# The first weight part at the head of SyncE's queue, the scale vector on ScalarE's, and a shorter warm-up of TensorE

## The chip, the cores and the metric

The program runs on the 8 cores of one Trainium2 chip, each with its own 512 tokens. The time of a run is the device time of its slowest core, in microseconds (us). A core has TensorE (PE in the rows, its weight loads PEld), VectorE (DVE), ScalarE (ACT), GpSimd (POOL) and SyncE (SP). SP and ACT each issue DMA transfers from a queue of their own; the transfers then run on the core's 16 DMA engines.

## The reference

One decoder layer over x (4096 tokens, width 1024), all in float32:

```python
h = rms_norm(x, pre_g)            # x * rsqrt(mean(x*x) + eps) * pre_g
proj = h @ w_in                   # 1024 x 2816, split into u, v, z_a, q, k, v_b, z_b
y_a = spatial_gating(gelu(u), gelu(v), ...) * silu(z_a)     # 128 x 128 mixing inside chunks
y_b = sliding_window_attention(q, k, v_b, sinks, rel_bias) * silu(z_b)
y = concatenate([y_a, y_b]) @ w_out
out = x + rms_norm(y, post_g)
```

`pre_g`, 1024 numbers, is the input's scale vector. It scales the rows of x turned on its side, and so it is needed before the first product of the projection.

## The kernel before

Every float32 operand of a large product is split into a high part (rounded to the type `F32R`) and a low part (what is left), and three products are made: high by high, high by low, low by high. x comes turned, in 8 tiles (`k` = 0 to 7) of 128 rows by 640 tokens: the core's 512 (`own`) and 128 of the block before (`halo`). The 768 columns of q, k and v of `w_in` come in 8 matching tiles `wq_raw`; the tiles of `k` = 0 and 1 (`EARLY`) come in three parts of 256 columns each (`PARTS`).

The order on every engine is written out by hand. The start of the program, which the change touches, is this:

- POOL sets `ones` (L536). PE waits for it and makes 11 products of 512 columns with it into a bank that nothing reads yet (`warm_up`, L657 to L662).
- SP issues, in this order: the scale vector `gain` (L463, 4 KB, one piece of 32 bytes for each of 128 partitions), the three parts of `wq_raw` of `k` = 0 (L469, 128 KB each), x tile 1 (L466, 320 KB), three parts of `k` = 1, x tile 2 and so on, all without a wait (L463 to L477).
- ACT issues x tile 0 (L1143, 320 KB), computes one element on `ones`, ahead of which its function table is loaded (L1146), waits for `gain` and for x tile 0, and makes the high part of the 512 own tokens (`split_qkv`, L942; the copy is L940). Then it makes the high parts of weight parts 1 and 2.
- DVE waits for the first weight part and makes its high part (L1290) and its low part (L1280), then the low part of x tile 0 for the own tokens (`x_lo`, L1284), and goes on with weight part 1 (`split_first`).
- PE's first product (`project_early`, L697) waits for `xt_hi_set` and `early_hi_set[0][0]`: for ACT's copy of x and for DVE's copy of weight part 0. Products 3 and 4 want the low weights, products 5 and 6 the low part of x.

After that PE goes through the rest of q, k, v (L717, L720), four groups of the projection (L653) with the attention between them, and the output product (L869). Then ACT, DVE and SP finish the last rows of the output.

Of the kernel before, what the change touches and what calls it, by code (L numbers as in the profile page):

```python
# [17 lines left out]
P = 128  # L18
# [10 lines left out]
def build(nc, x_t, x_rows, halo_mask, pre_g, w_in, ln_g, ln_b, w_spatial, b_spatial, sinks, rel_bias, w_out,  # L29
          post_g, bucket_onehot, identity, out):  # L30
    KT, _, TOKENS = x_t.shape
    SLOTS, _, D = x_rows.shape
    OWN = SLOTS - 1
    AW = ln_g.shape[1]
# [17 lines left out]
    with ctx:  # L52
        def sb(stack, name, shape, dt=F32):
            return stack.enter_context(nc.sbuf_tensor(name, shape, dt))
# [22 lines left out]
        gain = sb(ctx, "gain", [P, KT])  # L77
# [114 lines left out]
        ones = sb(over, "ones", [P, P], F32R)  # L192
# [33 lines left out]
        proj_b = ctx.enter_context(nc.psum_tensor("proj_b", [P, HALF], F32))  # L226
# [13 lines left out]
        def sem(name):  # L240
            return ctx.enter_context(nc.semaphore(name))

        gain_in, ident_in, consts_in, onehot_in, rel_in, sinks_in, ws_in, bias_out, bias_in, halo_in = (sem(s) for s in (
            "gain_in", "ident_in", "consts_in", "onehot_in", "rel_in", "sinks_in", "ws_in", "bias_out", "bias_in", "halo_in"))
# [208 lines left out]
        def _(sp):  # L453
# [6 lines left out]
                sp.dma_start(ring_part(ring_raw, g, i, 1),  # L460
                             GROUPS[g][:, 2 * pair:2 * pair + 2, :]).then_inc(ring_in[slot_of(g)][pair], 16)

            sp.dma_start(gain[:, :], pre_g).then_inc(gain_in, 16)  # L463
            for k in range(KT):
                if k:
                    sp.dma_start(xt_raw[:, 1, k, :], x_tiles[k]).then_inc(xt_in[k], 16)  # L466
# [178 lines left out]
        def _(pe):  # L645
# [11 lines left out]
            def warm_up():  # L657

                pe.wait_ge(ones_set, 1)
                for _ in range(11):  # L660
                    pe.matmul(proj_b[:, :], ones[:, :], ones[:, :].unsqueeze(1).to_broadcast([P, 4, P]),  # L661
                              start=True, stop=True)  # L662

            def sum_rel():

                pe.wait_ge(rel_parts_set, 2)
                pe.matmul(proj_b[:, 0:P], rel_wide[:, :], onehot_r[:, :], start=True, stop=True).then_inc(rel_summed, 1)
# [260 lines left out]
            at(118, turn_y, 1)  # L928

            warm_up()  # L930
            project_qkv()
            for g in (VA, U, ZB, ZA):
# [5 lines left out]
        def _(act):  # L938
            def copy(target, source, scale=1.0):
                return act.activation(target, source, ACTF.Copy, scale=scale)  # L940
# [195 lines left out]
            def split_v(pair):  # L1136
# [3 lines left out]
                act.wait_ge(scored, 2 * OWN)  # L1140
                copy(v_hi[:, two, :], v_act[:, two, :]).then_inc(v_hi_set, 1)

            act.dma_start(xt_raw[:, 1, 0, :], x_tiles[0]).then_inc(xt_in[0], 16)  # L1143

            act.wait_ge(ones_set, 1)
# [671 lines left out]
```

## Time and profile before

| | us |
|---|---|
| three runs | 201.73, 222.1, 222.23 (median 222.1) |
| profiled execution: its own time | 201.43 |
| its span on the slowest core (core 2) | 199.6 |
| spans of the eight cores | 198.5 to 199.6 |
| TensorE busy on core 2 | 192.7 (97%) |

The span runs from a core's first to its last instruction. Starts and durations in the rows are in us from the start of the span of the core that the group names; means of one instruction are in ns. A bracket at the end of a row gives the idle time of the engine before it and what ended it. TensorE's ends are modelled: a row of several products lasts until the last has drained, so the spacing of the starts tells more than the durations.

### The profile page before, as it was taken

The numbers are of one execution on the slowest core, as the hardware profiler recorded it, in microseconds if no ns is written. First come the engines' busy times: TensorE is split into PE (matmuls) and PEld (weight loads), VectorE is DVE, ScalarE is ACT, GpSimd is POOL, SyncE is SP. The second block draws the span as 40 slices with busy tenths as digits, with TensorE's granted clock in tenths as the row PEclk, the third lists the DMA queues.
The fourth block names the chain that finished last, engine by engine and source line by source line (L and its number), as shares of the span: only waits on it lengthen the run. The fifth ranks groups of instructions, "written<-read, shape, count | busy, mean of one in ns | idle before, by whom it ended". The sixth has DMA issues, their size and how long they took to land.

```text
span 199.6 us, 2762 instructions; the slowest of 8 cores (198.5 to 199.6 us)
## 1 busy us (share of the span) xinstructions
PE 192.7 (97%) x974; PEld 161.2 (81%) x974; DVE 166.0 (83%) x275; ACT 129.1 (65%) x238; POOL 50.2 (25%) x47
## 2 busy tenths in 40 slices
PE   7999999999999999999999999999999999999980
PEld 6898888988888878887888788878888888888870
DVE  0769997498897999789489988997899689897984
ACT  3478957118999728980999294586548776953430
POOL 1003000003930580060207992757300000000000
PEclk9999999999999999999999999999999999999998
DMA  4999996868973499999580300899500635540253
GB/s 122 239 285 319 357 325 232 198 226 178 167 172 114 116 277 108 96 94 141 129 286 28 105 0 0 277 286 261 231 0 0 210 80 175 187 191 0 105 215 105
DMA packets 18109, 33.12 MB, mean 166 GB/s; under 512 B 1504, under 2 KB 4640, under 8 KB 18096
## 3 DMA queue, kind: packets, MB, share of 16 engines
q1 hardware_dynamic: 16464, 29.80, 49.8%
q0 software_dynamic: 1344, 2.70, 10.8%
q10 hardware_dynamic: 288, 0.46, 0.6%
q8 instruction: 8, 0.13, 0.3%
q14 instruction: 5, 0.04, 0.1%
HBM read 30.33 MB, written 6.82 MB: 186 GB/s over the span
## 4 chain that ended last, share of the span: by engine, by line
PE 97%; DVE 1%; issue 0%; DVEq 0%; ACT 0%; POOL 0%; POOLq 0%
PE proj_a L653 22%; PE proj_b L653 22%; PE wide L869 17%; PE wide L717 6%; PE pv L827 4%; PE pv L720 3%; PE proj_b L661 3%; PE proj_a L717 2%; PE wide L697 2%; PE wide L720 2%; PE wide L785 2%; PE wide L647 2%; PE pv L653 1%; PE pv L647 1%; PE proj_a L869 1%; PE proj_b L869 1%
## 5 line engine op out<-in xcount | busy, mean ns | idle before, releaser
L653 PE MATMUL proj_b<-ring,xt 128*128 128x512 f32 x144 | 35.6, 394 | 0.0
L653 PE MATMUL proj_a<-ring,xt 128*128 128x512 f32 x144 | 35.1, 394 | 0.0
L653 PEld LDWEIGHTS proj_a<-ring,xt 128*128 128x128 f32 x144 | 26.7, 188 | 5.7
L653 PEld LDWEIGHTS proj_b<-ring,xt 128*128 128x128 f32 x144 | 26.5, 188 | 5.4
L568 POOL TENSOR_SCALAR_AFFINE_SELECT probs_t<-probs_t 128x512 fp32r<-128x512 f32 x16 | 15.7, 1000 | 36.3 <-ACT probs_t L940 32.9
L1341 DVE TENSOR_TENSOR ring<-ring_raw,ring 128x1024 fp32r<-128x1024 f32 x16 | 20.1, 1278 | 1.4 <-ACT ring L940 1.0
L940 ACT ACTIVATE ring<-ring_raw 128x1024 fp32r<-128x1024 f32 x16 | 16.1, 1050 | 0.1
L717 PE MATMUL wide<-xt,wq 128*128 128x512 f32 x54 | 15.3, 392 | 0.0
L653 PE MATMUL proj_a<-xt,ring 128*128 128x512 f32 x48 | 12.8, 398 | 0.0
L1032 ACT ACTIVATE probs<-probs,row 128x128 f32<-128x128 f32 x32 | 12.3, 387 | 0.0
L869 PE MATMUL wide<-wo,factor 128*128 128x512 f32 x40 | 11.9, 391 | 0.0
L653 PE MATMUL proj_b<-xt,ring 128*128 128x512 f32 x48 | 11.8, 394 | 0.0
L720 PE MATMUL pv<-wq,xt 128*128 128x256 f32 x54 | 11.5, 281 | 0.0
L717 PEld LDWEIGHTS wide<-xt,wq 128*128 128x128 f32 x54 | 10.2, 189 | 1.6
L653 PEld LDWEIGHTS proj_b<-xt,ring 128*128 128x128 f32 x48 | 8.9, 188 | 1.8
L720 PE MATMUL wide<-wq,xt 128*128 128x256 f32 x36 | 10.1, 280 | 0.0
L869 PE MATMUL wide<-wo,factors 128*128 128x512 f32 x40 | 10.0, 389 | 0.0
L653 PEld LDWEIGHTS proj_a<-xt,ring 128*128 128x128 f32 x48 | 8.5, 188 | 1.6
L720 PEld LDWEIGHTS pv<-wq,xt 128*128 128x128 f32 x54 | 8.9, 188 | 0.8
L940 ACT ACTIVATE xt<-xt_raw,gain 128x640 fp32r<-128x640 f32 (+1 forms) x8 | 6.5, 814 | 4.3 <-DMA xt_raw<-in_x_turned 4.2
L558 POOL TENSOR_SCALAR_AFFINE_SELECT ws_raw<-ws_raw 128x1024 f32<-128x1024 f32 x1 | 1.1, 1091 | 31.6 <-DVE q_stack L1392 31.6
L940 ACT ACTIVATE wq<-wq_raw 128x768 fp32r<-128x768 f32 (+1 forms) x11 | 6.9, 646 | 3.0 <-DMA wq_raw<-in_w_in 2.7
(213 smaller groups left out, 457.1 us busy)
## 6 DMA issues: line engine op xcount, KB each, us to landing
ring_raw<-in_w_in SPq DMA_DIRECT2D x16, 512.0 KB, 6.1
wo_raw<-in_w_out SPq DMA_DIRECT2D x5, 1024.0 KB, 6.1
wq_raw<-in_w_in SPq DMA_DIRECT2D x6, 384.0 KB, 9.5
xt_raw<-in_x_turned SPq DMA_DIRECT2D x7, 320.0 KB, 8.5
w_sum<-in_w_out SPq DMA_DIRECT2D x2, 1024.0 KB, 17.0
w_sum<-in_w_out POOLq DMA_DIRECT2D x2, 1024.0 KB, 22.1
wo_raw<-w_sum SPq DMA_DIRECT2D x2, 1024.0 KB, 10.1
xs<-in_x_rows SPq DMA_DIRECT2D x2, 512.0 KB, 10.4
```

The source lines that it names most:

```text
L568: pool.affine_select(out=probs_t[:, 1, part, heads, :], in_=probs_t[:, 0, part, heads, :].bitcast(F32), compare_op=ALU.is_ge, fill=0.0, ba ...
L647: return pe.transpose(target, source, ident[:, :])
L653: ins = pe.matmul(target, stationary(part), moving(w), start=(first and part == 0 and w == 0), stop=(last and part == 1))
L661: pe.matmul(proj_b[:, :], ones[:, :], ones[:, :].unsqueeze(1).to_broadcast([P, 4, P]), start=True, stop=True)
L697: pe.matmul(q_banks[j], wq[:, wq_place(k), w, j * P:(j + 1) * P], xt[:, part, k, P:TOKENS], start=start, stop=False)
L717: pe.matmul(q_banks[j], wq[:, wq_place(k), w, j * P:(j + 1) * P], xt[:, part, k, P:TOKENS], start=False, stop=stop)
L720: last = pe.matmul(kv_banks[slot], xt[:, part, k, token_slice(slot)], wq[:, wq_place(k), w, BW:QKV], start=False, stop=stop and slot >= 2)
L827: last = pe.matmul(pv[0:(2 - part) * HD, g, :], values, probs_t[:, s, part, GH * g:GH * g + GH, :].rearrange("p h q -> p (h q)"), start=(j ...
L869: ins = pe.matmul(target, factor(j, p, part)[:, k, :], (w_hi, w_lo)[w][j][:, k, columns], start=first and k == part == w == 0, stop=k == K ...
L940: return act.activation(target, source, ACTF.Copy, scale=scale)
L1032: last = act.activation(probs[:, h, :], probs[:, h, :], ACTF.Exp, bias=neg_max[:, h:h + 1], accum_out=row_sum[:, h:h + 1])
L1341: dve.tensor_tensor(ring_part(ring, g, i, 1), ring_part(ring_raw, g, i, 1), ring_part(ring, g, i, 0).bitcast(F32), ALU.subtract).then_inc( ...
```

## The change

Three edits. SP's list no longer has `gain`, so it begins with weight part 0. ACT issues `gain` ahead of x tile 0. The warm-up has 8 products of 512 columns and 4 of 128 in place of 11 of 512.

```diff
@@ SyncE
-            sp.dma_start(gain[:, :], pre_g).then_inc(gain_in, 16)
             for k in range(KT):
                 if k:
                     sp.dma_start(xt_raw[:, 1, k, :], x_tiles[k]).then_inc(xt_in[k], 16)
@@ TensorE, warm_up
                 pe.wait_ge(ones_set, 1)
-                for _ in range(11):
+                for _ in range(8):
                     pe.matmul(proj_b[:, :], ones[:, :], ones[:, :].unsqueeze(1).to_broadcast([P, 4, P]),
                               start=True, stop=True)
+                for _ in range(4):
+                    pe.matmul(proj_b[:, 0:P], ones[:, :], ones[:, :], start=True, stop=True)
@@ ScalarE
+            act.dma_start(gain[:, :], pre_g).then_inc(gain_in, 16)
             act.dma_start(xt_raw[:, 1, 0, :], x_tiles[0]).then_inc(xt_in[0], 16)
```

ScalarE from its first instruction, before (names: `xt_raw` is the raw x tile, `root_y` the one element that brings the function table in):

```order
L937 UNCONDITIONAL_BRANCH
L1143 DMA xt_raw<-in_x_turned 128x640
L940 ACT_TABLE_LOAD
L940 ACTIVATE root_y<-ones 128x1
L940 ACTIVATE xt<-xt_raw,gain 128x512
```

and of the change:

```order
L938 UNCONDITIONAL_BRANCH
L1144 DMA gain<-in_pre_norm_g 128x8
L1145 DMA xt_raw<-in_x_turned 128x640
L941 ACT_TABLE_LOAD
L941 ACTIVATE root_y<-ones 128x1
L941 ACTIVATE xt<-xt_raw,gain 128x512
```

The issue of the scale vector stands ahead of the first x tile and of the table load; nothing else on ScalarE moves. TensorE from its first instruction, before:

```order
L644 UNCONDITIONAL_BRANCH
L661 MATMUL proj_b<-ones 128x512 x11
L697 MATMUL proj_a<-xt,wq 128x512
L697 MATMUL wide<-xt,wq 128x512
L697 MATMUL proj_a<-xt,wq 128x512
```

and of the change:

```order
L643 UNCONDITIONAL_BRANCH
L660 MATMUL proj_b<-ones 128x512 x8
L663 MATMUL proj_b<-ones 128x128 x4
L698 MATMUL proj_a<-xt,wq 128x512
L698 MATMUL wide<-xt,wq 128x512
L698 MATMUL proj_a<-xt,wq 128x512
```

Three long products are gone and four short ones stand behind the eight that are left; the first product of the projection still follows the last of the warm-up.

## Rows read from the trace of the kernel before

**Rows 1.** The page: busy time of each engine, and the chain that ended last

```profile
PE 192.7 (97%) x974; PEld 161.2 (81%) x974; DVE 166.0 (83%) x275; ACT 129.1 (65%) x238; POOL 50.2 (25%) x47
...
PE 97%; DVE 1%; issue 0%; DVEq 0%; ACT 0%; POOL 0%; POOLq 0%
```

**Rows 2.** Spans and mean granted TensorE clock of the cores

```profile
core 1: 199.4 us, clock 0.991
core 2: 199.6 us, clock 0.996
core 3: 198.5 us, clock 0.992
core 4: 199.2 us, clock 0.990
```

**Rows 3.** Timeline of core 2, start of the program: start us, us, engine, line, operation

```profile
0.80 0.39 SPq L463 DMA_DIRECT2D gain<-in_pre_norm_g  x1
0.81 0.40 ACTq L1143 DMA_DIRECT2D xt_raw<-in_x_turned  x1
...
1.05 5.06 PE L661 MATMUL proj_b<-ones 128*128 128x512 f32 x11 [1.05 <-POOL ones L536]
...
1.24 1.36 SPq L469 DMA_DIRECT2D wq_raw<-in_w_in  x3
1.24 1.28 ACT L940 ACT_TABLE_LOAD   x1 [1.24 <-PEq L1810]
2.54 0.20 ACT L940 ACTIVATE root_y<-ones 128x1 f32<-128x1 f32 x1
...
4.57 0.72 ACT L940 ACTIVATE xt<-xt_raw,gain 128x512 fp32r<-128x512 f32 x1 [1.83 <-DMA xt_raw<-in_x_turned]
...
5.18 0.29 DVE L1290 CAST wq<-wq_raw 128x256 fp32r<-128x256 f32 x1 [5.18 <-DMA wq_raw<-in_w_in]
...
5.91 0.63 PE L697 MATMUL proj_a<-xt,wq 128*128 128x512 f32 x1
...
6.34 0.63 PE L697 MATMUL wide<-xt,wq 128*128 128x512 f32 x1
...
7.12 0.40 PE L697 MATMUL wide<-xt,wq 128*128 128x512 f32 x1
...
7.36 0.40 PE L697 MATMUL proj_a<-xt,wq 128*128 128x512 f32 x1
```

**Rows 4.** Timeline of core 1, the same stretch

```profile
4.81 0.72 ACT L940 ACTIVATE xt<-xt_raw,gain 128x512 fp32r<-128x512 f32 x1 [2.07 <-DMA xt_raw<-in_x_turned]
5.63 0.29 DVE L1290 CAST wq<-wq_raw 128x256 fp32r<-128x256 f32 x1 [5.63 <-DMA wq_raw<-in_w_in]
...
6.07 0.47 PE L697 MATMUL proj_a<-xt,wq 128*128 128x512 f32 x1 [0.52 <-DVE wq L1290]
...
7.10 0.19 PEld L697 LDWEIGHTS proj_a<-xt,wq 128*128 128x128 f32 x1 [0.30 <-DVE xt L1284]
```

**Rows 5.** Timeline of core 4, the same stretch

```profile
1.05 4.16 PE L661 MATMUL proj_b<-ones 128*128 128x512 f32 x11 [1.05 <-POOL ones L536]
...
4.80 0.72 ACT L940 ACTIVATE xt<-xt_raw,gain 128x512 fp32r<-128x512 f32 x1 [2.07 <-DMA xt_raw<-in_x_turned]
...
5.59 0.49 PE L697 MATMUL proj_a<-xt,wq 128*128 128x512 f32 x1 [0.37 <-ACT xt L940]
```

**Rows 6.** Timeline of core 3, its first product

```profile
5.17 0.39 PE L697 MATMUL proj_a<-xt,wq 128*128 128x512 f32 x1
```

**Rows 7.** Core 2, DMA issued before 1.5 us: KB, us from issue to landing

```profile
xt_raw<-in_x_turned ACTq DMA_DIRECT2D x1, 320.0 KB, 3.7
wq_raw<-in_w_in SPq DMA_DIRECT2D x1, 128.0 KB, 3.8
gain<-in_pre_norm_g SPq DMA_DIRECT2D x1, 4.0 KB, 3.0
```

**Rows 8.** Core 2 by stretch: busy us, PEclk, DMA share, GB/s

```profile
3.00:4.00 1.00, 1.00 (x4) 0.81 (x3) 0.00 (x0) 0.00 (x0) 0.00 (x0) 1.00 1.02 366
```

**Rows 9.** Core 2, short products in a row, and the next

```profile
38.69 0.61 PE L675 MATMUL proj_b<-ones,x_sum_parts 128*128 128x2 f32 x5
39.16 0.48 PE L717 MATMUL proj_a<-xt,wq 128*128 128x512 f32 x1
```

**Rows 10.** Core 2, the last product

```profile
193.49 0.28 PE L869 MATMUL wide<-wo_step_hi,factors_last 128*128 128x256 f32 x1
```

## The prediction, made before the changed kernel ran

> **What bounds the kernel.** I read the page's busy times and its chain of waits first. TensorE is busy 97% of the span and is 97% of the chain [rows 1]: nothing after the start holds it up for long, so what the change can give or take lies where TensorE begins. Then I read the spans of the cores and the start of four of them. Core 3 makes its first real product at 5.17 us and has a span of 198.5; core 4 at 5.59 and 199.2; core 1 at 6.07 and 199.4 [rows 2, 4 to 6]. A first product 0.90 us later goes with a span 0.9 us longer, so I pass a shift of the start on to the end one for one, which is rather too much (core 4's span is 0.7 longer for 0.42). Core 2, the slowest at 199.6, begins at 5.91, earlier than core 1, but runs its first products at the low clock: two of its first starts, 5.91 and 6.34, are 0.43 apart (512 columns at 1.2 GHz), those at 7.12 and 7.36 are 0.24 apart (2.4 GHz) [rows 3]. Five starts from 5.91 to 7.36 take 1.45 us; at the high clock four gaps would be some 0.95, so core 2 pays 0.5 us there. The PEclk column reads 1.00 in the stretch from 3 to 4 us too [rows 8]; it does not show the low level there, and I go by the spacing.
>
> **What each core waits for at the start.** The first product needs three things: the end of the warm-up, ACT's high part of x, and DVE's high part of weight part 0. On core 2 the warm-up ends it: 11 products from 1.05, the next at 5.91 with no idle time in its row, though the weight copy was done at 5.18 + 0.29 = 5.47 and the x copy at 4.57 + 0.72 = 5.29 [rows 3]. On core 1 it is the weights: copy done at 5.92, product at 6.07, after 0.52 us of idle time [rows 4]. On core 4 it is x: copy done at 5.52, product at 5.59 [rows 5]. So each edit acts on another core, and the slowest core after the change is what counts.
>
> **Edit 1, `gain` leaves SP's queue.** SP's first weight issue moves from 1.24 to 0.80, by 0.44 us [rows 3], and all of SP's issues behind it move with it. I take 0.44 for the landing of weight part 0: core 1's copy would be done near 5.48, core 2's near 5.03. Bounds: nothing, if the part only waits on the 16 engines, which move 366 GB/s there [rows 8]; and about 1 us if it also stops standing behind the 128 small pieces of `gain`, which land 3.0 us after their issue [rows 7]. Either way the weights come before x below, so the choice does not enter the sum.
>
> **Edit 2, `gain` goes ahead of x tile 0 on ACT's.** ACT's issue of x moves from 0.81 to about 1.24. The table load (1.24 for 1.28) and the one-element copy (2.54 for 0.20) move with it by 0.43 and end near 3.2, before anything they could delay at 4.57 [rows 3]: no cost; their cover is the 1.83 us wait for x, and without it they would cost the 0.43. `gain` itself is issued at the same time as before and is no later than x. The x tile is what the change makes late. From above: if x moves only once `gain` has landed (0.80 + 3.0 = 3.8 on core 2) and then shares the engines half and half with the weights, 320 KB at 183 GB/s take 1.8 us and it lands at 5.6 against 0.81 + 3.7 = 4.5, 1.1 late; alone on the engines at 366 GB/s, 4.7, 0.2 late [rows 7, 8]. From below: nothing, if the engines and not the issue set its landing. I take 0.44, one issue, which lies between and is the row nearest.
>
> From the start of the x copy to the first product it is 0.79 us on core 4 (4.80 to 5.59, of which 0.72 is the copy) [rows 5]. So the x path gives the first product at 4.81 + 0.44 + 0.79 = 6.04 on core 1, where it was 6.07; at 4.80 + 0.44 + 0.79 = 6.03 on core 4, where it was 5.59; and at 4.57 + 0.44 + 0.79 = 5.80 on core 2, where it was 5.91. Beside that one wait goes: on core 1 the fifth product waits 0.30 us of weight-load idle time for DVE's low part of x, which starts late because DVE was held by the late weights [rows 4]; half of this is covered by the spacing of the products, so some 0.1 us is won. What is late next is the x copy on every core.
>
> Here the Trainium skill speaks against the edit. By "DMA: Bandwidth & Descriptors", section "Queues, rings and completion order", one DMA engine takes the descriptors of one ring in order. By that rule x stands behind the small pieces on the same ring, where before it stood behind nothing, and its delay would go past the one issue; the trace shows small pieces slow to land, 3.0 us for 4 KB, but not yet x behind them. By the rule the sum would come out as in rival C.
>
> **Edit 3, the shorter warm-up.** The 11 products and the step to the next take 5.91 - 1.05 = 4.86 us on core 2 at 0.43 each plus a slow first [rows 3]. Three fewer take 3 x 0.43 = 1.28 away. Four of 128 columns come back: at least a quarter of 0.43 each, 0.43 in all; at most, by the nearest short products, 0.094 each at the high clock ((39.16 - 38.69) / 5) and so 0.19 at the low one, 0.75 in all [rows 9]. The warm-up then ends between 5.06 and 5.4 on core 2, against 5.91, and earlier where the clock is up before. That is before x is ready (5.80), so none of the 0.5 to 0.85 us reaches the end: it becomes a pause of 0.4 to 0.75 us on core 2 and 0.6 to 1.0 on core 1.
>
> **The sum.** Core 1: 6.04 - 6.07 - 0.1 = -0.1. Core 2: the first product is 0.11 earlier, but at the low clock until about 7.0 as before, so half of it, -0.05. Core 4: +0.4 less the 0.1, to 199.5. The slowest core stays at 199.5 to 199.6, and with 1.83 us around the span (201.43 - 199.6) I get **201.4 us**, no change. SP's other transfers come 0.44 earlier; TensorE does not wait for them (97% busy), so I cost that at nothing, and the work at the end, from the last product at 193.49 on core 2 [rows 10], is the same.
>
> **Rivals.**
>
> A. *The clock comes late.* The mechanism is the pause in front of the first product. With the old warm-up core 2 still ran at 1.2 GHz at 5.91 and rose near 7.0, after 6 us of unbroken products; core 4, whose 11 products took only 4.16 us, had risen some 3 us after 1.05 [rows 3, 5]. If on a core that has not risen by the end of the shorter warm-up the pause makes it begin again, the rise comes 3 to 6 us after a first product at about 6.0, and half of that stretch is lost: 1.5 to 3.0 us, less the 0.5 that core 2 pays now. That gives +1.0 to +2.5 on the slowest core, 202.4 to 203.9, middle 203.1. It decides once one of eight cores is caught so. For it: core 2 is such a core, and the pause is new to it. Against it: the pause is well under 1 us, and cores 1 and 4 had pauses of 0.52 and 0.37 us and kept their clock, though they had it already [rows 4, 5]. This one ends on the slow side.
>
> B. *x is no later.* If x lands when it did, weights and warm-up are both out of the way and the x path gives 4.81 + 0.79 = 5.60 on core 1 and 5.36 to 5.4 on core 2: -0.5, 200.9 us. For it: x and the weights share engines that are full from 3 us on [rows 8], and x could win from them what it lost at the issue. Against it: it was then at the head of a queue and no longer is.
>
> C. *x is later than one issue*, held behind the pieces of `gain`: at the upper bound of 1.1 us the first product of core 1 comes at 6.70, +0.6, 202.0 us. At the middle, 0.8, it is +0.3. For it: three weight parts are now issued before x. Against it: 4 KB is little to move.
>
> That the change does not do what it says is excluded by the order of instructions.
>
> **How the numbers follow.** The forecast (201.1 to 201.7) gets 0.45, A 0.30, B 0.12, C 0.13. All four lie within 2% (197.4 to 205.5), which is about what a measurement of this kernel can tell from no change: 0.98 for the same, 0.01 each for faster and slower. The likeliest case's own range is 201.0 to 201.8; with B, C and A up to its middle it is 200.8 to 203.1. The three runs shown stand at two levels, 201.7 and 222.1 to 222.2, their median at the upper one; my sum is made against the profiled execution, 201.43, and nothing in the change can move a run from one level to the other. A median of the changed kernel may stand at either, so the range I give reaches from 200.8 to the upper level with 0.4 added, 222.6.
>
> **What would show each step.** Weight part 0's copy on DVE starts 0.4 us earlier or more. ACT's x copy starts 0.44 us later, and its end, not DVE's, is named as what the first product waited for, on all cores. A pause of 0.4 to 1 us stands between warm-up and first product on the slower cores. Spans stay at 199.5. Starts 0.43 apart beyond 8 us on some core would show A; an x copy at its old time would show B; one 0.8 us late or more, C. The forecast is wrong if another core than the ones computed sets the end, or if the pause has an effect on the clock.

## The result, and the profile after

The changed kernel takes **205.83 us** (median; 205.31 to 206.17 in five runs, and one at 233.1); the kernel before, run beside it, 222.05 (201.73 to 222.23). Both medians hide two levels of the chip, one some 10% above the other, and the comparison goes by the runs at the lower one: ratio **1.0183, 95% interval 1.0139 to 1.0227**, some 3.7 us slower. The time lies in the predicted range only because that range reached to the upper level, which is luck; the forecast, 201.4 and no change, missed.

The spans of the cores, the view of [rows 2]:

```profile
core 0: 202.3 us, clock 0.984
core 1: 201.4 us, clock 0.986
core 2: 201.5 us, clock 0.990
core 3: 201.4 us, clock 0.989
core 4: 199.7 us, clock 0.993
core 5: 203.2 us, clock 0.994
core 6: 201.1 us, clock 0.993
core 7: 204.0 us, clock 0.978
```

Before, all eight lay between 198.5 and 199.6. Now all eight are beyond that, and four (cores 0, 1, 3 and 7) have a lower mean clock than any core had (0.990 was the lowest). The page of core 7, to be read against [rows 1]: TensorE's work is nearly the same (192.7 us of core 2 before, 194.0 now), its share of the chain falls from 97% to 93%, and a transfer of x enters the chain with 3%.

```profile
PE 194.0 (95%) x975; PEld 162.2 (80%) x975; DVE 165.8 (81%) x275; ACT 128.7 (63%) x238; POOL 50.2 (25%) x47
...
PEclk9769999999999999999999999999999999999998
...
PE 93%; DMA 3%; DVE 1%; ACT 0%; issue 0%; ACTq 0%; DVEq 0%
```

PEclk is TensorE's granted clock in tenths, one digit for 5.1 us: low in the second and third. Where the time is can be seen in the timeline of core 7 (start us, us, engine, line, operation):

```profile
0.80 1.33 SPq L468 DMA_DIRECT2D wq_raw<-in_w_in  x3
0.81 0.40 ACTq L1144 DMA_DIRECT2D gain<-in_pre_norm_g  x1
...
1.24 0.45 ACTq L1145 DMA_DIRECT2D xt_raw<-in_x_turned  x1
...
3.46 0.29 DVE L1292 CAST wq<-wq_raw 128x256 fp32r<-128x256 f32 x1 [3.46 <-DMA gain<-in_pre_norm_g]
...
4.35 0.56 PE L663 MATMUL proj_b<-ones 128*128 128x128 f32 x4
...
7.53 0.72 ACT L941 ACTIVATE xt<-xt_raw,gain 128x512 fp32r<-128x512 f32 x1 [4.31 <-DMA xt_raw<-in_x_turned]
...
8.30 0.80 PE L698 MATMUL proj_a<-xt,wq 128*128 128x512 f32 x1 [3.40 <-ACT xt L941]
...
8.89 0.63 PE L698 MATMUL wide<-xt,wq 128*128 128x512 f32 x1
...
9.32 0.63 PE L698 MATMUL proj_a<-xt,wq 128*128 128x512 f32 x1
```

Two things are new. **x is late**: its copy starts at 7.53 (4.62 in the kernel before on this core), TensorE stands 3.40 us behind it, and the first real product comes at 8.30 instead of 5.78. **The clock falls**: the starts from 8.89 on are 0.43 apart, 512 columns at 1.2 GHz, and go on so. The stretches of core 7 say when (columns as in [rows 8]; the PEclk column stands third from the end):

```profile
7.00:7.50 0.50, 0.00 (x0) 0.00 (x0) 0.00 (x0) 0.00 (x0) 0.00 (x0) 0.91 0.92 250
7.50:8.00 0.50, 0.00 (x0) 0.00 (x0) 0.00 (x0) 0.47 (x1) 0.00 (x0) 0.50 1.02 270
...
14.00:14.50 0.50, 0.50 (x6) 0.50 (x5) 0.50 (x2) 0.50 (x2) 0.26 (x1) 0.77 0.92 264
```

The clock goes to 0.50 during the wait, and is back only within 14.0 to 14.5. The two shares of core 7 are 2.5 us of late start, and half of the 5.9 us from 8.30 to 14.2, about 2.9; their 5.4 are somewhat more than the 4.9 us that the span grew (199.1 to 204.0). Core 6 shows the second share nearly alone. Its first product is just 0.30 later than before (5.57 to 5.87), its span 2.4 longer (198.7 to 201.1), and its starts stay 0.43 apart until 10.7:

```profile
4.63 0.95 PE L663 MATMUL proj_b<-ones 128*128 128x128 f32 x4
5.87 0.80 PE L698 MATMUL proj_a<-xt,wq 128*128 128x512 f32 x1 [0.29 <-ACT xt L941]
6.47 0.63 PE L698 MATMUL wide<-xt,wq 128*128 128x512 f32 x1
6.89 0.63 PE L698 MATMUL proj_a<-xt,wq 128*128 128x512 f32 x1
...
8.17 2.93 PE L698 MATMUL wide<-xt,wq 128*128 128x512 f32 x7
10.94 0.28 PE L702 MATMUL wide<-wq,xt 128*128 128x256 f32 x1
```

Not every core pays so. The length of the four short products tells the clock at the end of the warm-up: 0.95 us at 1.2 GHz, 0.56 at 2.4. On cores 2, 3, 4, 5 and 6 they took 0.95. Three of these, cores 6, 2 and 5, then made their products at the low clock up to 10.7, 9.5 and 12.8, after pauses of 0.29, 0.78 and 2.39 us. The two others had the high clock from their first real product on, after 1.10 (core 4) and 2.19 us (core 3). Core 4, whose row of short products is the one of core 6 above:

```profile
6.68 0.50 PE L698 MATMUL proj_a<-xt,wq 128*128 128x512 f32 x1 [1.10 <-ACT xt L941]
7.02 0.39 PE L698 MATMUL wide<-xt,wq 128*128 128x512 f32 x1
7.25 0.40 PE L698 MATMUL proj_a<-xt,wq 128*128 128x512 f32 x1
```

On cores 0, 1 and 7 the high clock was there before the pause (short products of 0.58 and 0.56 us) and fell afterwards, after pauses of 2.56, 1.73 and 3.40 us; on cores 0 and 1 it fell at about 8.1 and 8.0, when the real products already ran, and was back at 11.5 and 11.4.

### The profile page after: what moved, and what is told of

The parts are those of the page before. It is cut to its first block, busy times and chain, and to the rows that moved or that the text cites. A ratio compares the mean times of both kernels' runs of the same rounds, so it can differ in the third digit from the quotient of the medians.

```text
span 204.0 us, 2764 instructions; the slowest of 8 cores (199.7 to 204.0 us)
## 1 busy us (share of the span) xinstructions
PE 194.0 (95%) x975; PEld 162.2 (80%) x975; DVE 165.8 (81%) x275; ACT 128.7 (63%) x238; POOL 50.2 (25%) x47
## 3 DMA queue, kind: packets, MB, share of 16 engines
q0 software_dynamic: 1344, 2.70, 10.2%
## 4 chain that ended last, share of the span: by engine, by line
PE 93%; DMA 3%; DVE 1%; ACT 0%; issue 0%; ACTq 0%; DVEq 0%
PE proj_a L652 22%; PE proj_b L652 22%; PE wide L870 16%; PE wide L718 6%; PE pv L828 4%; PE pv L721 3%; DMA xt_raw<-in_x_turned 3%; PE wide L698 3%; PE proj_a L718 2%; PE wide L721 2%; PE wide L786 2%; PE wide L646 2%; PE pv L652 1%; PE pv L646 1%; PE proj_a L870 1%; PE proj_b L870 1%
## 5 line engine op out<-in xcount | busy, mean ns | idle before, releaser
L652 PE MATMUL proj_a<-xt,ring 128*128 128x512 f32 x48 | 12.8, 398 | 0.0
L721 PE MATMUL pv<-wq,xt 128*128 128x256 f32 x54 | 11.5, 281 | 0.0
L718 PEld LDWEIGHTS wide<-xt,wq 128*128 128x128 f32 x54 | 10.2, 189 | 1.6
L1286 DVE SCALAR_TENSOR_TENSOR xt<-xt_raw,gain,xt 128x640 fp32r<-128x640 f32 (+2 forms) x9 | 7.2, 803 | 4.1 <-ACT xt L941 4.1
```

The lines of the kernel that those rows point to most:

```text
L652: ins = pe.matmul(target, stationary(part), moving(w), start=(first and part == 0 and w == 0), stop=(last and part == 1))
L718: pe.matmul(q_banks[j], wq[:, wq_place(k), w, j * P:(j + 1) * P], xt[:, part, k, P:TOKENS], start=False, stop=stop)
L721: last = pe.matmul(kv_banks[slot], xt[:, part, k, token_slice(slot)], wq[:, wq_place(k), w, BW:QKV], start=False, stop=stop and slot >= 2)
L1286: return dve.scalar_tensor_tensor(out=xt[:, 1, k, tokens], in0=xt_raw[:, 1, k, tokens], scalar=gain[:, k:k + 1], in1=xt[:, 0, k, tokens].b ...
```

## The experiments

Seventeen runs were made, of fifteen kernels. The table gives for each what the argument uses: when x tile 0 is issued, the start of ScalarE's copy of it and of the first weight copy (mean of the eight cores, in us), the first real product (mean, and latest core), and the ratio to the kernel before. Where a kernel ran twice, both means stand there, and the latest core of the two in brackets. A dash means that two runs at most could be compared, and no ratio was formed; the text gives them.

| kernel | x issued | x copy | weight copy | first product | ratio |
|---|---|---|---|---|---|
| before | 0.81 | 4.39 | 4.96 | 5.61, 6.07 | 1 |
| after | 1.23 | 6.43 | 3.71 | 7.21, 8.30 | 1.0183 |
| e1 queues only | 1.24 | 6.64 | 3.45 | 7.41, 8.02 | 1.0127 |
| e2, e10 warm-up only | 0.81 | 4.25, 4.35 | 4.71, 5.17 | 5.37, 5.72 (6.34) | 1.0048 |
| e3 gain behind x | 0.81 | 5.78 | 5.78 | 6.55, 7.47 | - |
| e4 4 KB ahead of x | 1.24 | 6.65 | 6.03 | 7.42, 8.06 | - |
| e5 queues, 19 warm-ups | 1.24 | 6.54 | 3.65 | 7.91, 8.32 | 1.0087 |
| e6 one piece ahead of x | 1.34 | 6.63 | 5.81 | 7.41, 8.36 | - |
| e7 gain second on SP | 0.80 | 5.33 | 5.33 | 6.15, 6.67 | 1.0036 |
| e8 x and weights late | 1.35 | 5.79 | 6.57 | 7.01, 7.78 | 1.0113 |
| e9 x heads SP | 0.80 | 4.49 | 4.86 | 5.79, 6.00 | 0.9990 |
| e11 weights wait | 1.22 | 5.52 | 6.35 | 6.79, 7.47 | - |
| e12 x tile 1 first | 1.23 | 7.21 | 6.04 | 7.98, 8.93 | - |
| e13 x held 0.36 | 1.17 | 6.44 | 6.75 | 7.27, 8.18 | 1.0129 |
| e14 copy held | 0.81 | 4.54 | 4.86 | 5.64, 6.05 | - |
| e15, e17 x held, on SP | 1.17 | 5.14, 5.50 | 6.34, 6.42 | 6.78, 6.86 (7.46) | 1.0092 |
| e16 table load held | 0.81 | 4.41 | 5.15 | 5.99, 6.29 | 1.0000 |

**Which half of the change costs.** e1 makes the two queue edits and keeps the 11 warm-up products:

```diff
-            sp.dma_start(gain[:, :], pre_g).then_inc(gain_in, 16)
...
+            act.dma_start(gain[:, :], pre_g).then_inc(gain_in, 16)
             act.dma_start(xt_raw[:, 1, 0, :], x_tiles[0]).then_inc(xt_in[0], 16)
```

> The changed kernel with the old warm-up of 11 products of 512 columns: the two DMA edits alone. Theory 1 (behind): x tile 0 lands late because it now stands behind the 4 KB of the scale vector and one issue later on ScalarE's queue. Theory 2 (plug): it lands late because the scale vector no longer holds the weight parts back on SyncE's queue, so they take the DMA engines first. Both expect the x copy to start as late as in the changed kernel, 5.1 to 7.5 us against 4.08 to 4.81 before. They differ in the next kernels. On the clock: if the short warm-up is what put the 2.4 GHz level off, the rise comes by about 7 us on every core, no core falls back, and the slowest span is about 2.2 us over before, 201.8 (first product up to 8.3 against 6.07). If the pause that the late x makes is enough by itself, spans stay at 203 to 204.

Measured: 204.57 us, ratio 1.0127 (1.0097 to 1.0158), spans 199.4 to 202.2, x as late as in the changed kernel. The old warm-up does not keep the clock either: on cores 2 and 5 it falls after pauses of 2.24 and 2.38 us, and on cores 1 and 7 it comes only at 10.3 and 10.2, after pauses of 1.11 and 0.95. e2 makes the warm-up edit alone:

```diff
-                for _ in range(11):
+                for _ in range(8):
...
+                for _ in range(4):
+                    pe.matmul(proj_b[:, 0:P], ones[:, :], ones[:, :], start=True, stop=True)
```

> The kernel before with the warm-up of 8 products of 512 and 4 of 128 columns: the warm-up edit alone. x and weights land as before (x copy at 4.1 to 4.8, weight copy at 4.4 to 5.6). The first product is bound by them, at 5.0 to 6.1 us, after a pause of 0.1 to 1.0. If pauses of that size leave the clock alone, the slowest span is 199.2 to 199.6, the time -0.1% or so. If they put the rise off on a core that has not risen by 5 us, its first products stay 0.43 apart to 9 us or later and the slowest span is 200.5 to 202.

One run could be compared, 202.67; the undisturbed cores had spans of 198.4 to 199.9. So it was run again, in more rounds:

> The warm-up edit alone once more, in more rounds, since one comparable run was too few. Undisturbed cores of the earlier runs had spans of 199.4 in the median (before 199.5) and 201.4 at most (before 200.7). If the short warm-up alone costs through the clock now and then, the ratio is 1.001 to 1.004 and now and then a core shows 0.43 us between products up to 9 us or later. If it costs nothing, 0.999 to 1.001.

Measured: 201.91 to 203.70 us in the nine runs that could be compared, ratio 1.0048 (1.0030 to 1.0067): the warm-up edit costs half a per cent with the queues as before. In its profile cores 1, 3, 4 and 5 have spans of 199.2 to 199.9, cores 0 and 2 of 201.1 and 201.0 (6 and 7, with a mean clock of 0.86, are left out). Core 0's timeline shows why:

```profile
4.63 0.95 PE L664 MATMUL proj_b<-ones 128*128 128x128 f32 x4
...
5.93 0.77 PE L699 MATMUL proj_a<-xt,wq 128*128 128x512 f32 x1 [0.35 <-DVE wq L1292]
...
7.77 0.63 PE L699 MATMUL proj_a<-xt,wq 128*128 128x512 f32 x1
...
8.20 2.67 PE L699 MATMUL wide<-xt,wq 128*128 128x512 f32 x7
10.70 0.29 PE L703 MATMUL wide<-wq,xt 128*128 128x256 f32 x1
```

A pause of 0.35 us, and then starts 0.43 apart (7.77, 8.20) up to 9.9; the seven products from 8.20 take 2.50 us, where at the low clock they would take 3.0. Core 2, with a pause of 0.33, does the same. Core 1 of this execution paused for 1.22 us, but its short products had already run at 2.4 GHz (its four took 0.56 us, core 0's 0.95), and its first two real ones, at 6.21 and 6.52, are followed by starts 0.23 apart: it kept the clock, and its span is 199.5. Core 7, like core 0 at the low clock in its short products (0.95), paused for 0.76 and yet had starts 0.23 apart from 6.65 on. So a pause on a core whose clock is not up can keep it low, and does not always. e5 tests the clock from the other side: queue edits as in e1, warm-up of 19 products (`range(19)` for `range(11)`), which leaves no pause, or a short one, on a core whose clock is long up.

> The changed kernel's two DMA edits with a warm-up of 19 products of 512 columns, long enough to reach the late x. x copy as late as in the changed kernel (5.1 to 7.5 us). If the pause before the first product is what keeps TensorE at 1.2 GHz, there is now no pause over 1 us, the clock rises by 7.1 us on every core and does not fall back, and the span of each core is its first product plus 193.3: at most 8.3 + 193.3 = 201.6, about 1 us under the kernel with 11. If the clock is late for another reason, some cores keep 0.43 us between products up to 10 us or later and the slowest span stays at 202.2 or more.

Measured: 203.84 us, 1.0087 (1.0063 to 1.0110), by the medians faster than e1 although its first real product is 0.5 us later on average; the two intervals overlap. No core falls back; core 7 (the first row holds eight of the 19 warm-up products):

```profile
5.92 2.18 PE L660 MATMUL proj_b<-ones 128*128 128x512 f32 x8
8.24 0.50 PE L696 MATMUL proj_a<-xt,wq 128*128 128x512 f32 x1
8.58 0.39 PE L696 MATMUL wide<-xt,wq 128*128 128x512 f32 x1
8.81 0.39 PE L696 MATMUL proj_a<-xt,wq 128*128 128x512 f32 x1
```

Its spans are all between 199.9 and 201.3, where those of e1 reach 202.2 and of the changed kernel 204.0. The other runs say the same more clearly than the intervals do: the longest span of a run is 201.3 to 201.9 in the four of e5 that could be compared, 202.2 to 202.5 in the three of e1, and 203.1 to 204.1 in the five of the changed kernel. What is left, 0.87%, is late work without a loss of clock.

**What makes x late: something ahead of it on its queue?** e3 moves `gain` behind x on ScalarE's queue, weights at the head of SyncE's; e4 leaves the kernel before as it is and puts a second, unused 4 KB copy of `gain` ahead of x; e6 puts a copy of one 4 KB piece there instead of 128 small ones.

In this order (e3 on e1; e4 and e6 on the kernel before; their wait for the spare transfer stands far behind):

```diff
-            act.dma_start(gain[:, :], pre_g).then_inc(gain_in, 16)
             act.dma_start(xt_raw[:, 1, 0, :], x_tiles[0]).then_inc(xt_in[0], 16)
+            act.dma_start(gain[:, :], pre_g).then_inc(gain_in, 16)
```

```diff
+            act.dma_start(spare[:, :], pre_g).then_inc(spare_in, 16)
             act.dma_start(xt_raw[:, 1, 0, :], x_tiles[0]).then_inc(xt_in[0], 16)
```

```diff
+            act.dma_start(xs[0:1, 0, :], x_rows[1][0:1, :]).then_inc(spare_in, 16)
             act.dma_start(xt_raw[:, 1, 0, :], x_tiles[0]).then_inc(xt_in[0], 16)
```

> The kernel before with the scale vector's copy moved from the head of SyncE's queue to behind x tile 0 on ScalarE's: x is at the head again, with nothing ahead of it and issued at 0.81; the weights are at the head of SyncE's. Warm-up as before. Theory 1 (behind): x lands as before, 3.2 to 3.9 us after its issue. Theory 2 (plug): the weights take the engines, x lands 1 us late or more. The x copy waits for the scale vector too, which now lands after x. First product by theory 1 at 5.2 to 6.0, time the same or 0.2% less; by theory 2 at 6.3 to 8.3 and time 1 to 2% more.

> The kernel before, with a second copy of the scale vector (4 KB, to a tile that nothing reads) issued on ScalarE's queue ahead of x tile 0. SyncE's queue still has the scale vector ahead of the weights. Theory 1 (behind): x lands as late as in the changed kernel, 3.8 to 6.2 us after its issue. Theory 2 (plug): both queues have the same small pieces first, x and weights start together and x is late by its one issue and by sharing, 0.4 to 1 us, copy at 4.6 to 5.8. Time by theory 1 +1 to +2%, by theory 2 +0.1 to +0.5%.

> The kernel before with another 4 KB copy ahead of x tile 0 on ScalarE's queue: one row of 4 KB into one partition, one piece on one DMA engine, in place of the 128 pieces of 32 bytes of the earlier trial. x is issued one slot later, as there. Theory 1a (the issue slot is what makes x late): x copy as late as with the small pieces, 6.2 to 7.3 us. Theory 1b (the small pieces hold the queue): x late by one issue, copy at 4.5 to 5.3, time +0.1 to +0.3%.

e3 had no run that could be compared. In its profile both copies wait for `gain`, which lands only 3.9 to 5.4 us after its issue, and start together at 5.14 to 6.69 (VectorE waits for `gain` ahead of its first weight copy, L1624); undisturbed spans are 198.9 to 201.6. x itself lands 3.5 to 4.4 us after its issue, at 4.79 on average: 0.5 us later than in the kernel before (4.31), not the 1 us or more of theory 2. e4: one comparable run, 205.07, x copy 6.17 to 7.29. e6: one comparable run, 206.39, x copy 5.75 to 7.58. So the small pieces are not needed for it: one piece does it as well. e7 tries `gain` second on SyncE's queue, x first on ScalarE's (the issue of `gain` moves behind weight part 0):

```diff
-            sp.dma_start(gain[:, :], pre_g).then_inc(gain_in, 16)
...
+                        if k == 0 and c == 0:
+                            sp.dma_start(gain[:, :], pre_g).then_inc(gain_in, 16)
```

> The kernel before with the scale vector second on SyncE's queue, behind weight part 0 and ahead of parts 1 and 2; x first on ScalarE's. Warm-up of 11 as before. Expected if small pieces hold up what stands behind them on their own queue alone: x tile lands within 0.5 us of before, weight part 0 lands about 0.5 to 1 us earlier, the scale vector 0.5 to 1.5 us later, so that the x copy starts at 4.6 to 6; time -0.2 to +0.6%. If the scale vector's landing is what counts on both ScalarE and VectorE, as with the scale vector behind x (both copies started together there, at 5.1 to 6.7), the two copies start together again at 5 us or later and the time is +0.5 to +1%.

201.81 to 203.74 us in the six runs that could be compared, ratio 1.0036 (1.0003 to 1.0069). The copies of x and of the weights now both wait for `gain` (4.95 to 5.89); x itself lands at 5.10 on average. e9 puts x at the head of SyncE's queue, ahead of the weights, and `gain` alone on ScalarE's:

```diff
-            sp.dma_start(gain[:, :], pre_g).then_inc(gain_in, 16)
+            sp.dma_start(xt_raw[:, 1, 0, :], x_tiles[0]).then_inc(xt_in[0], 16)
...
-            act.dma_start(xt_raw[:, 1, 0, :], x_tiles[0]).then_inc(xt_in[0], 16)
+            act.dma_start(gain[:, :], pre_g).then_inc(gain_in, 16)
```

> The kernel before with the two first transfers exchanged: x tile 0 at the head of SyncE's queue, ahead of the weight parts, and the scale vector alone at the head of ScalarE's. Warm-up of 11. Theory H (head start): x keeps its slot ahead of the weights and lands 3 to 3.9 us after its issue; the x copy starts at 4.1 to 4.9; the weights now stand behind 320 KB instead of behind 4 KB on their queue, and weight part 0 lands 0 to 0.7 us later. Time -0.1 to +0.3%. Theory L expects the same of x. If the small pieces beside x are what slow it, x lands earlier than before.

201.93 us, 0.9990 (0.9979 to 1.0001): nothing lost, nothing won that could be told. x issued at 0.80 is early whichever queue it is on.

**Is it the weights?** e8 makes everything one slot late (a 4 KB piece heads each queue), so that x is ahead of the weights again; e11 makes SyncE wait for `gain` to land before it issues any weight; e12 puts x tile 1 at the head of SyncE's queue.

In this order (e8 on e6, e11 and e12 on e1):

```diff
+            sp.dma_start(xs[0:1, 1, :], x_rows[2][0:1, :]).then_inc(spare_in, 16)
             sp.dma_start(gain[:, :], pre_g).then_inc(gain_in, 16)
```

```diff
+            sp.wait_ge(gain_in, 16)
             for k in range(KT):
```

```diff
+            sp.dma_start(xt_raw[:, 1, 1, :], x_tiles[1]).then_inc(xt_in[1], 16)
             for k in range(KT):
-                if k:
+                if k > 1:
```

> The kernel with one 4 KB piece ahead of x tile 0 on ScalarE's queue, and now another such piece at the head of SyncE's too, ahead of the scale vector: x tile 0 and the weight parts are both issued one slot later than in the kernel before, x one slot ahead of the first weight part again. Theory H (head start: x must be issued one slot ahead of the weights): x lands in about the time after its issue that it takes in the kernel before, 3.2 to 3.9 us, and the x copy starts at 4.5 to 5.3 us; spans 199.0 to 200.4, time +0.2%. Theory L (x issued after 1.2 us is slow whatever the weights do): x copy at 5.8 to 7.6 as with the one piece alone, slowest span 202 to 204.

> The two DMA edits with the warm-up of 11, and SyncE now waits until the scale vector has landed before it issues the first weight part: no weight traffic beside x tile 0 for its first microseconds. Theory C (the weights' traffic is what slows x): x lands 2.9 to 3.9 us after its issue at 1.24, the x copy starts at 4.2 to 5.3 on all cores, and no packet of x takes over 0.6 us. Theory L (x issued at 1.24 is slow by itself): x copy at 5.5 or later on most cores. The weights land 3 us later than in the changed kernel, so the kernel as a whole is slower, by 1% or more; only the landing of x is read.

> The two DMA edits with the warm-up of 11, and SyncE issues x tile 1 (320 KB in 128 pieces of 2,560 bytes) ahead of the first weight part. x tile 0 on ScalarE's queue now has another x tile beside it in place of weight parts of 1,024-byte pieces. If any large traffic beside x tile 0 makes it late, its copy starts at 5.1 us or later as in the changed kernel. If it is the weight parts with their short pieces, the two tiles share the engines evenly at some 350 GB/s, 640 KB in 1.9 us from 2.2 us on, and the copy starts at 4.5 to 5.1. The weights land later, and the kernel as a whole is slower by 0.5 to 1.5%.

e8: 204.51 us, 1.0113 (1.0096 to 1.0130), x copy 4.36 to 6.68: neither theory as written. e11: one run, 205.14 beside 202.19, x copy 4.47 to 6.05. e12: one run, 205.81 beside 202.19, x copy 6.48 to 8.16: another x tile beside it makes x tile 0 late too, so the short pieces of the weights are not needed for it. With the weights behind it x is 0.8 us (e8, 5.79 against 6.63 of e6) and 1.1 us (e11, 5.52 against 6.64 of e1) less late, but still over a microsecond later than before. A second cause is left.

**The moment of issue.** In all these runs x was issued later and something stood ahead of it. e13 is the kernel before with x held back by a wait, and nothing ahead:

```diff
+            act.wait_ge(keys_set, 1)
             act.dma_start(xt_raw[:, 1, 0, :], x_tiles[0]).then_inc(xt_in[0], 16)
```

> The kernel before, with ACT's issue of x tile 0 held back until the second fill of GpSimd is done (about 1.14 us), so that it is issued near 1.2 us as in the changed kernel, but with nothing in front of it on its queue; gain still heads SP's queue and the warm-up keeps its 11 products. Theory T (being issued one slot later is enough, whatever stands in front): x's copy starts between 5.0 and 7.5 us on most cores, the first real product lies at 6.3 to 8, undisturbed spans 201 to 203, time 1.01 to 1.02 of the kernel before. Theory Q (what is in front of x on its own queue makes it late): x's copy starts at 4.4 to 5.2 us, 0.4 later than before, first product 5.2 to 6.1, spans 199.3 to 200, ratio 0.999 to 1.003.

204.84 us, ratio 1.0129 (1.0092 to 1.0165), as much as e1. Core 3:

```profile
1.17 0.41 ACTq L1144 DMA_DIRECT2D xt_raw<-in_x_turned  x1
1.24 1.36 SPq L469 DMA_DIRECT2D wq_raw<-in_w_in  x3
1.61 1.28 ACT L940 ACT_TABLE_LOAD   x1 [1.61 <-POOL prev_keys L541]
...
7.10 0.72 ACT L940 ACTIVATE xt<-xt_raw,gain 128x512 fp32r<-128x512 f32 x1 [3.99 <-DMA xt_raw<-in_x_turned]
7.29 0.29 DVE L1291 CAST wq<-wq_raw 128x256 fp32r<-128x256 f32 x1 [7.29 <-DMA wq_raw<-in_w_in]
```

x is issued 0.36 us later than before, alone on its queue, and its copy comes 3.03 us later than on this core before (4.07); the weights, issued when they always were, are late too (7.29; 4.45 before). The engines' traffic on this core, by half microseconds (last column GB/s), in e13 and then in the kernel before:

```profile
2.50:3.00 0.50, 0.50 (x3) 0.40 (x2) 0.00 (x0) 0.49 (x2) 0.00 (x0) 1.00 1.52 113
3.00:3.50 0.50, 0.50 (x3) 0.40 (x2) 0.00 (x0) 0.10 (x1) 0.00 (x0) 1.00 1.67 87
3.50:4.00 0.50, 0.50 (x3) 0.40 (x2) 0.00 (x0) 0.00 (x0) 0.00 (x0) 1.00 0.26 37
4.00:4.50 0.50, 0.50 (x3) 0.42 (x3) 0.00 (x0) 0.00 (x0) 0.00 (x0) 1.00 0.03 10
4.50:5.00 0.50, 0.50 (x4) 0.25 (x2) 0.00 (x0) 0.00 (x0) 0.00 (x0) 1.00 0.97 325
```

```profile
2.50:3.00 0.50, 0.50 (x3) 0.40 (x2) 0.00 (x0) 0.22 (x2) 0.00 (x0) 1.00 0.80 289
3.00:3.50 0.50, 0.50 (x3) 0.40 (x2) 0.00 (x0) 0.00 (x0) 0.00 (x0) 1.00 0.99 379
3.50:4.00 0.50, 0.50 (x3) 0.40 (x2) 0.00 (x0) 0.00 (x0) 0.00 (x0) 1.00 1.83 343
4.00:4.50 0.50, 0.50 (x3) 0.36 (x3) 0.05 (x1) 0.43 (x1) 0.00 (x0) 1.00 0.63 141
4.50:5.00 0.50, 0.50 (x4) 0.41 (x3) 0.47 (x2) 0.29 (x1) 0.00 (x0) 1.00 0.34 30
```

Both have a **hole**, a microsecond in which hardly anything moves (37 and 10 GB/s; 141 and 30). In the kernel before it opens once x has passed; in e13 x is caught in it, and the traffic is low ahead of it too (113 and 87 GB/s). It is not one core's own: in e13 all eight are at 0 to 51 GB/s from 4.0 to 4.5. In the changed kernel core 7 has a hole at 4.5 to 5.0 (35 GB/s), and x lands behind it; there all eight cores are slow earlier as well, with 47 to 98 GB/s at 2.5 to 3.0, where they moved 76 to 321 before. So e13 shows that a late issue alone is enough for a lateness of this size. That it acts in the changed kernel by the same course isn't shown, since the traffic of the two differs.

One more thing moved with the late x of all these runs: ScalarE's table load, from 1.24 to 1.6 or later. In the next four expectations theory T is the moment of x's issue, and theory L no longer x but this table load. e14 was to hold it, e15 to keep it early with x late (gain on ScalarE's queue at 0.81, x held at the head of SyncE's), e16 holds it alone:

In this order (e15 on e9, the others on the kernel before):

```diff
-            act.wait_ge(ones_set, 1)
+            act.wait_ge(keys_set, 2)
             copy(root_y[:, 0:1], ones[:, 0:1].bitcast(F32))
```

```diff
+            sp.wait_ge(keys_set, 1)
             sp.dma_start(xt_raw[:, 1, 0, :], x_tiles[0]).then_inc(xt_in[0], 16)
```

```diff
-            act.wait_ge(ones_set, 1)
+            act.wait_ge(powers_set, 1)
+            act.wait_ge(keys_set, 2)
             copy(root_y[:, 0:1], ones[:, 0:1].bitcast(F32))
```

> The kernel before with one thing changed: ScalarE's one-element copy, and with it the table load ahead of it, waits for GpSimd's fourth operation, so the table load starts near 1.6 us instead of 1.24, as it does in every run so far in which x came late (1.61 to 1.76 us). The issues of x (0.81), gain (0.80) and the weights (1.24) are where they were. Theory T (the moment at which x is issued decides): x's copy at 4.1 to 4.8, first product 5.2 to 6.1, spans 198.5 to 200, ratio 0.999 to 1.002. Theory L (the later table load makes the transfers of the start slow): x's copy at 5 to 7.5, spans 201 to 203, ratio 1.01 or more.

> The kernel before with gain issued on ScalarE's queue at 0.81 us and x tile 0 at the head of SyncE's, held back there until GpSimd's second fill (about 1.14 us); the table load of ScalarE stays at 1.24 us. So x is issued near 1.17 us with nothing in front of it, as in the run before, but the table load is early. Theory T (the moment of x's issue): x's copy at 5 to 7.5, spans 201 to 203, ratio 1.01 or more. Theory L (the later table load): x's copy at 4.4 to 5.2, first product near 5.5 to 6.1 (the weights are issued 0.3 later than before), spans 199.3 to 200.5, ratio 0.999 to 1.004.

> The kernel before with the table load itself held back (the run e14 held only the copy behind it, so its table load stayed at 1.24 us): it now waits for GpSimd's fourth operation and starts at 1.5 to 1.6 us. x is issued at 0.81, gain at 0.80 and the weights at 1.24 as before. Theory T (the moment of x's issue alone): x's copy at 4.0 to 5.2 us, first product 5.2 to 6.1, spans 198.5 to 200, ratio 0.999 to 1.002. Theory L (the later table load makes the first transfers slow): x's copy at 5.2 us or later on most cores, first product beyond 6.1, spans above 200.5, ratio 1.005 or more.

> The kernel of e15 again (gain on ScalarE's queue at 0.81 us; x tile 0 at the head of SyncE's, held to 1.17 us; table load at 1.21), whose profile showed x's copy at 4.24 to 5.58 us, the weights' at 5.96 to 6.71 and the first product at 6.4 to 7.2, but with only one time that can be compared. Theory T expects x's copy as in e13 (5.6 to 7.4) and a ratio of 1.010 to 1.018; theory L expects 4.2 to 5.6 again, and, since the weights are 0.37 us later than in e9 and now come last, a ratio of 1.003 to 1.007.

e14 did not do what it says: the wait went to the copy behind the table load, which stayed at 1.24. It is the kernel before once more, and came out as that (201.70 and 201.96 in the two comparable runs, x copy 4.01 to 5.25). In e16 the load did move:

```profile
1.59 1.28 ACT L940 ACT_TABLE_LOAD   x1 [1.59 <-POOL prev_keys L541]
4.04 0.72 ACT L940 ACTIVATE xt<-xt_raw,gain 128x512 fp32r<-128x512 f32 x1 [0.95 <-DMA xt_raw<-in_x_turned]
```

(core 3), and nothing came of it: x copy 4.41 on average, ratio 1.0000 (0.9986 to 1.0014). The table load is out. e15 had one comparable run (202.86); e17, the same kernel again, took 203.69 to 204.59 in four, ratio 1.0092 (1.0065 to 1.0119), with the table load at 1.21 and x's copy at 4.31 to 5.87. That is above what theory L asked for, and x's copy is earlier than theory T asked for: T is right that the moment of issue costs, and too high in its size, since here, other than in e13, x is 0.44 us ahead of the weights.

The table then falls into three classes. x issued at 0.8, ahead of the weights, and not held back by `gain`: mean copy at 4.25 to 4.54 (before, e2, e9, e10, e14, e16). x issued at 1.17 to 1.35, but 0.26 us or more ahead of the weights: 5.14 to 5.79 (e8, e11, e15, e17). x issued at 1.17 to 1.34 with the weights issued before it or within 0.1 us of it: 6.43 to 6.65 (after, e1, e4, e5, e6, e13). Each step costs about a microsecond. e12, with an x tile ahead of it on the other queue, is later still (7.21). e3 and e7 give the fourth case, x issued at 0.8 but no earlier than the weights: by its landing x is there 0.5 and 0.8 us later than in the kernel before. So the lost lead alone costs less than a microsecond, and it is the late issue and the lost lead together that make two.

## Why the prediction was wrong, by its steps

**Edit 2, the x tile: the step that failed.** It took one issue, 0.44 us, with 0 and 1.1 as bounds; measured are 1.0 (cores 2 and 6) to 3.1 us (core 5), 2.0 on average. Both of its bounds came from the rate of the engines, [rows 7, 8]: 366 GB/s for 3 to 4 us. I took a rate seen for one microsecond as the rate of the whole start, and read no stretch behind it; core 3's next microsecond in the kernel before, 141 and 30 GB/s, was there to be read. A bound "from above" that divides kilobytes by the best rate, or by half of it, is no upper bound. e13 shows the size by itself: 0.36 us of lateness at the issue become 2.05 at the copy. e17 splits it: 1.1 for the moment of issue (5.50 against 4.39 before) and 0.9 for the lost lead over the weights (6.44 in e13 against 5.50). Why a late issue costs more than its own delay stays open. From the x copy to the first product it took 0.77 on core 7, where 0.79 was used; that step held. Passing the start on to the span one for one was rather too much, as it said: in e5, where no clock is lost, the latest first product is 2.25 us later than before and the longest span 1.7 longer.

The sentence on the Trainium skill foresaw the direction and not the cause. x is later than one issue, as rival C has it, but e13 has nothing ahead of x on its ring and is no earlier, so the order within a ring isn't needed for it. With the weights issued with x or before it the copy comes at 6.43 to 6.65, with them behind it at 5.14 to 5.79. Another statement of the Trainium skill, "DMA: Bandwidth & Descriptors", section "Queues, rings and completion order", bears on that: an engine takes the queues in turn, a packet from each. The times fit it, but no row here shows the turns.

**Edit 3, the warm-up: costed at nothing, and wrong.** Its end was nearly right (the last of the four short products is done at 4.9 on core 7 and at 5.6 on core 6; 5.06 to 5.4 forecast for core 2, where it is 5.58). The pause was not 0.4 to 1 us but 0.29 to 3.40. And the pause has a price: alone it makes 1.0048 (e10), and on top of the queue edits the difference between e1 and the changed kernel, 1.0127 to 1.0183, points the same way, though those two intervals overlap. This is **rival A**, and its mechanism occurs: e10's core 0, not up at the end of the warm-up, pauses 0.35 us, stays at 1.2 GHz to 9.9 and has a span of 201.1, while core 1, up before a pause of 1.22, keeps the clock. It is no rule, though: cores 3 and 4 of the changed kernel and core 7 of e10 were not up either, paused 2.19, 1.10 and 0.76 us, and had the high clock from the first or second real product on. What decides between such cores stays open. I gave A 0.30 and let "well under 1 us" speak against it; 0.35 was enough. Its price, +1.0 to +2.5, holds for e10 (1.6 in the spans, core 0 against core 1) and for core 6 of the changed kernel (some 2.1), but was made for a pause below 1 us. Behind the long waits a second form appears that was not foreseen, a clock that had risen and falls again, during the wait (core 7) or soon behind it (cores 0 and 1).

**Edit 1, the weights.** Taken at 0.44 earlier; 1.25 on average (4.96 to 3.71), above the bound of 1. On all eight cores the copy is no longer released by the weights but by `gain` (core 7's row at 3.46 says so): VectorE waits for `gain` ahead of this copy (L1624), which the prediction left out. As forecast this did not enter the sum, since x is last.

**The table load and the one-element copy** were costed at nothing, and e16 confirms it (1.0000, 0.9986 to 1.0014).

**The sum.** Rivals A and C happened together, and each was priced as if alone; C, besides, with a size that e13 shows to be about half of what was measured (up to 1.1 against 2.05). The 3.7 us divide into late x (1.8 us by e5's 0.87%), a clock that comes late or falls with the old warm-up (0.8 us, e5 to e1) and the shorter warm-up (1.1 us, e1 to after); these are steps between neighbouring ratios, so that they add up proves nothing, and the intervals of both last steps overlap. The forecast of no change beyond 2% is neither borne out nor refuted, with an interval of 1.39% to 2.27%; no change at all is excluded.

**What would have shown each step.** The list said "x copy 0.8 late or more, C" and "starts 0.43 apart beyond 8 us, A". Both are in the profile.

## What to carry to other kernels

At the start of a program, issue first the large transfer that the first product needs last, and do not let it give up its place: here 0.4 us at the issue were 2 us at the landing, and which of the two queues it was on made no difference (e9). Before a transfer is moved, read the traffic of the kernel in half microseconds behind the point where it lands, not the best rate. A warm-up that reaches the end of the wait cost less here than one that ended before it (e5 against e1), though it delayed the first product on some cores. Cut it by the latest core's wait, not by the mean, since a pause on a core whose clock is not up can cost more than the products that were saved.

## What the runs showed of the hardware

- The transfers of a core stop for about a microsecond shortly after the start: 10 to 37 GB/s on core 3 of e13 at 3.5 to 4.5 us, 30 GB/s at 4.5 to 5.0 on the same core of the kernel before. In e13 all eight cores have it at once (0 to 51 GB/s from 4.0 to 4.5). It isn't the table load (e16) nor the weights' traffic alone (e11, where no weight was issued before 2.4 and core 3 moved 20 GB/s from 4.0 to 4.5). All runs used all eight cores, so whether they slow each other was not tested. What it is, and what sets its time, stays open.
- One wait written ahead of ScalarE's first activation did not hold its table load, two did: in e14 the load stayed at 1.24, in e16 it moved to 1.59.
- TensorE's granted clock can fall from 1.00 to 0.50 in a wait of 3.40 us and be back only some 6.7 us later (core 7 of the changed kernel, 7.5 to 14.2). After a pause of 1.73 us it fell when products had run again for 1.1 us (core 1, at 8.0).
- A pause of 0.35 us kept one core at 1.2 GHz to 9.9 us (e10, core 0), and one of 2.19 us did not keep another there (core 3 of the changed kernel); both had not reached 2.4 GHz before it.
- The PEclk column reads 1.00 while starts 0.43 us apart show 1.2 GHz, at the start of the program (core 6 of the changed kernel to 10.7); it shows 0.50 only once the clock has risen and fallen.
- Four kilobytes are not quick to land: `gain` took 2.6 us in the changed kernel on core 7 and 3.9 to 5.4 behind x (e3).
